# Private double half-buffers for the cached keys and values of a hybrid decoder layer, with a reordered start, seam and first merge

**Trace summary.** How to read it: one execution, slowest core, us unless ns; L and a number is a source line. 1 busy time by engine, 2 the same in 40 slices (tenths; PEclk the granted TensorE clock), 3 DMA queues, 4 the chain that set the end, 5 groups by cost and what they waited for, 6 DMA issues and landing times.

```text
span 1723.2 us, 29994 instructions; the slowest of 8 cores (1688.5 to 1723.2 us)
## 1 busy us (share of the span) xinstructions
PE 1376.9 (80%) x9074; PEld 707.2 (41%) x9074; DVE 1013.7 (59%) x1611; ACT 796.7 (46%) x1570; POOL 548.6 (32%) x759
## 2 busy tenths in 40 slices
PE   2888989777787888867887868689898778799994
PEld 1444545333333444423344334344343334355543
DVE  3566776463477678635377756654367675764343
ACT  2666665242256566522356555452245565452221
POOL 4123344211424144534223222343313222343201
PEclk9999999988899999989899989899999999899998
DMA  9798988864489799387748676837859558728654
GB/s 183 132 173 142 157 143 147 162 187 138 125 189 143 118 141 157 137 268 261 228 109 152 107 131 107 172 97 216 280 146 185 103 95 151 129 103 272 224 170 173
DMA packets 74006, 278.00 MB, mean 161 GB/s; under 512 B 13930, under 2 KB 21226, under 8 KB 52586
## 3 DMA queue, kind: packets, MB, share of 16 engines
q0 software_dynamic: 26752, 187.51, 55.3%
q1 hardware_dynamic: 47098, 88.57, 15.9%
HBM read 360.76 MB, written 54.43 MB: 241 GB/s over the span
## 4 chain that ended last, share of the span: by engine, by line
PE 42%; DMA 30%; DVE 9%; issue 8%; ACT 5%; POOL 2%; SPq 2%; DVEq 1%; ACTq 0%; POOLq 0%
PE psb L106 36%; DMA slab<-wcat 15%; DMA ssm_s<-s_h0n 5%; PE psb L105 4%; DMA s_xin<-spx 2%; PE psb L109 2%; DMA s_h0n<-sts 2%; DVE cacc L134 2%; SPq L156 2%; DMA nw_bc<-nw 1%; DMA xt<-xp 1%; DMA slab<-wb 1%; DMA s_cdg<-scd 1%; DVE xn L134 1%; ACT E L121 1%
## 5 line engine op out<-in xcount | busy, mean ns | idle before, releaser
L106 PE MATMUL psb<-hT,slab 128*128 128x512 bf16 x2560 | 618.9, 393 | 62.4 <-DVE gtmp L134 20.4
L106 PEld LDWEIGHTS psb<-hT,slab 128*128 128x128 bf16 x2560 | 251.6, 101 | 360.3 <-issue 111.5
L134 DVE SCALAR_TENSOR_TENSOR cacc<-cext,cwT,cacc 128x512 f32<-128x512 f32 x288 | 238.4, 835 | 25.2 <-ACT cext L121 4.3
L124 POOL TENSOR_TENSOR xdd<-xdt,ecd 128x512 bf16<-128x512 bf16 x64 | 70.0, 1094 | 384.1 <-DVE xdt L124 248.6
L106 PE MATMUL psb<-slab,hT 128*128 128x512 bf16 x512 | 129.6, 403 | 43.8 <-DMA slab<-wcat 33.2
L134 DVE SCALAR_TENSOR_TENSOR MT<-E,CBm 128x512 bf16<-128x512 f32 x128 | 99.5, 789 | 81.4 <-ACT E L121 81.0
L121 ACT ACTIVATE gt<-psb 128x512 f32<-128x512 f32 x96 | 56.5, 596 | 164.0 <-PE psb L106 164.0
L106 PE MATMUL psb<-ysT,slab 128*128 128x512 bf16 x512 | 116.0, 384 | 0.1
L124 DVE TENSOR_TENSOR s_h0n<-s_h0n,psb 128x512 f32<-128x512 f32 x64 | 43.4, 685 | 118.5 <-POOL s_h0n L124 74.7
L121 ACT ACTIVATE cacc<-psb,cbT,cwT 128x512 f32<-128x512 f32 x96 | 74.8, 779 | 82.6 <-PE psb L106 76.7
L124 POOL TENSOR_TENSOR s_h0n<-s_h0n,s_cdg 128x512 f32<-128x512 f32 x64 | 69.1, 1084 | 90.5 <-ACT s_h0b L121 90.1
(11 more groups left out here) (312 smaller groups left out, 2532.3 us busy)
## 6 DMA issues: line engine op xcount, KB each, us to landing
slab<-wcat POOLq DMA_DIRECT2D x84, 1024.0 KB, 15.2
slab<-wb POOLq DMA_DIRECT2D x62, 1024.0 KB, 7.3
wb<-wcat POOLq DMA_DIRECT2D x16, 1024.0 KB, 16.8
s_h0n<-sts SPq DMA_DIRECT2D x64, 256.0 KB, 6.1
ssm_s<-s_h0n SPq DMA_DIRECT2D x64, 256.0 KB, 6.8
xt<-xp SPq DMA_DIRECT2D x22, 512.0 KB, 8.0
slab<-ck POOLq DMA_DIRECT2D x8, 1024.0 KB, 14.0
slab<-cv POOLq DMA_DIRECT2D x8, 1024.0 KB, 12.6
```

The lines of the kernel that those rows point to most:

```text
L106: return self.e.matmul(out, lhsT=lhsT, rhs=rhs, start=start, stop=stop)
L124: return Dry() if self.e is None else self.e.tensor_tensor(out=out, in0=in0, in1=in1, op=op)
L134: return Dry() if self.e is None else self.e.scalar_tensor_tensor(out=out, in0=in0, scalar=scalar, in1=in1, op0=op0, op1=op1)
```

**Timings so far.**

| what | value |
|---|---|
| median of 3 runs | 1717.35 us (1716.17 to 1721.34) |
| profiled execution, its own time | 1724.75 us |
| its span, slowest core (3) | 1723.2 us |
| spans of the 8 cores | 1688.5 to 1723.2 us |
| mean granted TensorE clock by core | 0.926 to 0.936 |
| busy TensorE matmul / VectorE / ScalarE / GpSimd | 80% / 59% / 46% / 32% |
| DMA queue issued by GpSimd | 187.51 MB, 55.3% of 16 engines |
| DMA queue issued by SyncE | 88.57 MB, 15.9% of 16 engines |
| chain that ended last | PE 42%, DMA 30%, DVE 9%, issue 8%, ACT 5% |

**Reference program.**

```python
h = _rmsnorm(x, norm_w)
proj = jnp.einsum('bld,de->ble', h, w_in)
u_pool, z_pool, z_ssd, xbc, dt_raw, q, z_att, gate_logits = jnp.split(proj, _split_points(), axis=-1)
y_pool = _pool_mixer(pool_ext, pos0, w_pool_grp, pool_scale) * jax.nn.silu(z_pool)
xbc_c = jax.nn.silu(_causal_dwconv(conv_ext, conv_w, conv_b))
...
y_ssm, h_new = _ssd_scan(xs, dt, A, Bm, Cm, h0)
y_ssd = _rmsnorm(y_ssm * jax.nn.silu(z_ssd), ssd_norm_w)
y_att = _mem_attention(q, mem_k, mem_v) * jax.nn.silu(z_att)
gates = jax.nn.sigmoid(gate_logits)
merged = (gates[:, :, 0] * (y_pool @ w_pool_out)
          + gates[:, :, 1] * (y_ssd @ w_ssd_out)
          + gates[:, :, 2] * (y_att @ w_att_out))
x_out = x + merged @ w_out          # then a final RMSNorm
```

**Patch.** Four things are done at once. (1) Cached keys and values leave the slab ring: each unit is loaded as two halves of 128x2048 into two private buffers laid over an unused part of `ysT`. One unit is worked at the end of each of the slots 0 to 7; GpSimd issues the loads of unit m in slot m (unit 0 in the seam), once TensorE has finished unit m-1. The ring then holds weights alone. (2) In the first merge SyncE issues the selector rows of the sample and its next inputs ahead of the history rows and of the next tile's rows; the DRAM-to-DRAM copy of `pool_s` is issued at t = 1 instead of before t = 0. (3) In the seams the output product n of the tile before comes one conv block later on TensorE, ScalarE, VectorE and GpSimd. (4) At the start the first row block of x, then the norm weights, then the other blocks and the sample rows are issued first; the first slab load waits for `xr1_in`, the next three for the sample rows (`tail_in`); the roots of the first norms come before the rest of the constants.

```diff
-    CACHE = {t: {name: tuple(kv_ + str(m) for m in ms) for name, ms in (("QU0", (0, 1)), ("QU1", (2, 3)), ("X2", (4,)), ("QU2", (5, 6)), ("X3", (7,)))}
-             for t, kv_ in ((2, "K"), (3, "V"))}
...
-            for x in CACHE.get(t, {}).get(name, ()):
-                slab((x[0], int(x[1:])), int(x[1:]))
...
@@ pool_setup
-        load_slabs(e, 0)
         e.dma(dtw.a(0, [32, 8], [1, 32]), bass.AP(w_dt_d.h, 0, [[32, 128], [128 * 32, 8], [1, 32]])).then_inc(*mark("dtw_in", by=16))
...
+        pool_root(e, 0, 0)
+        pool_root(e, 0, 1)
+        e.wait_ge(*at("xr1_in", 0, 3))
+        load_slabs(e, 0)
+        for j in range(2, 4):
+            pool_root(e, 0, j)
+        e.wait_ge(*at("tail_in", "s", 0))
+        load_slabs(e, NSLAB - 1)
+        pool_root(e, "s", 0)
...
-        e.wait_ge(*at("xt1_in", 0, 1))
-        e.wait_ge(*at("xr1_in", 0, 3))
-        load_slabs(e, NSLAB - 1)
-        for j in range(4):
-            pool_root(e, 0, j)
-        pool_root(e, "s", 0)
@@ act_yT
-        if g == 3 and t == 2:
-            e.wait_ge(*at("pT_out"))
-        if g == 3 and t == 3:
-            e.wait_ge(*freed("vo", 7))
+        if g and t == 2:
+            e.wait_ge(*(at("pT_out") if g == 3 else filled("ks", 7)))
+        if g and t == 3:
+            e.wait_ge(*(freed("vo", 7) if g == 3 else filled("vo", 7)))
@@ pe_seam (act_seam, dve_seam and pool_seam alike, one block later)
-            if old and (n < 4 if not new else 1 <= n < 5):
-                pe_out(e, t - 1, n - 1 if new else n)
+            if old and (n < 4 if not new else 2 <= n < 6):
+                pe_out(e, t - 1, n - 2 if new else n)
@@ pool_seam, pool_slot
+        if t >= 2:
+            pool_cache(e, t, 0)
...
+        if t >= 2 and 1 <= s < 8:
+            pool_cache(e, t, s)
@@ pe_slot (act_slot, dve_slot alike; the calls at j == 0 and 1 go)
+        pe_cache(e, t, s)
@@
+    def pool_cache(e, t, m):
+
+        e.wait_ge(*(filled("ks" if t == 2 else "vo", m - 1) if m else filled("p", t - 1, 1, 7)))
+        for sub in range(2):
+            e.dma(sm.cb[sub].a(0), (ck_d if t == 2 else cv_d).a(m * 128 * 4096 + sub * 2048, [1, 2048])).then_inc(*mark("cb_in", t, m, by=16))
 
     def pe_sK(e, m):
-        key, sk = ("ks", m), ("K", m)
+        key = ("ks", m)
...
-        e.wait_ge(*slab_at(sk))
+        e.wait_ge(*at("cb_in", 2, m))
...
-                        i = e.mm(pf[b].a((h * 2 + mc) * 16 + sub * 8, [1, 8]), slab_of(sk).a(sub * 2048 + (h * 2 + dc) * 256 + mc * 128, [1, 128]),
+                        i = e.mm(pf[b].a((h * 2 + mc) * 16 + sub * 8, [1, 8]), sm.cb[sub].a((h * 2 + dc) * 256 + mc * 128, [1, 128]),
@@ sp_merge, t == 0
+            sp_s_sel(e)
+            sp_s_conv(e, 2)
+            sp_s_cdn(e)
+            for s in range(3, 6):
+                sp_s_conv(e, s)
+            sp_nextnorm(e, t, 0)
             sp_s_r(e)
-            sp_nextnorm(e, t, 0)
-            sp_s_sel(e)
-            sp_s_cdn(e)
-            for s in range(2, 6):
-                sp_s_conv(e, s)
@@ sp_program
+        sp_norm(e, 0, 0, xp_d, 0)
+        e.dma(nw_bc.a(0), bass.AP(nw_d.h, 0, [[0, 128], [1, 1024]])).then_inc(*mark("nw_in", 0, by=16))
+        for j in range(1, 4):
             sp_norm(e, 0, j, xp_d, j * 128)
-        e.dma(nw_bc.a(0), bass.AP(nw_d.h, 0, [[0, 128], [1, 1024]])).then_inc(*mark("nw_in", 0, by=16))
+        sp_norm(e, "s", 0, xs_d, 0)
         sp_setup(e)
-        sp_norm(e, "s", 0, xs_d, 0)
```

More of the change, by code:

```diff
@@ L384, in load_slabs @@
                 e.wait_ge(*filled(*slab_end.get(slab_list[n - NSLAB][0], ())))
[L385 to L394, removed]
+            src, row = wcat_d, index
+            row_ = SLABS.index(key[0]) - 18 if key[0] != "M" else -1
+            if row_ >= 0 and (key[1] or row_ >= 8):
+                src, row = wb_d, row_
+                e.wait_ge(*at("wb%d_out" % (row % 2), row))
+            e.dma(slabs[n % NSLAB].a(0), src.a(row * 128 * 4096, [1, 4096])).then_inc(*mark("slab%d_in" % (n % NSLAB), *key, by=16))
             loaded[0] = n + 1
@@ L1340, in act_seam @@
                     act_hT(e, "mem", n - 6, mhT, 256)
-            if old and (n < 4 if not new else 2 <= n < 6):
-                act_out(e, t - 1, n - 2 if new else n)
+            if old and (n < 4 if not new else 3 <= n < 7):
+                act_out(e, t - 1, n - 3 if new else n)
         if not new:
@@ L1380, in dve_seam @@
                     dve_norm(e, "mem", n - 4, mnw_bc, at("mnw_in"))
[L1381 to L1386, removed]
+            m = n - 1 if new else n
+            if old and 0 <= m < 4:
+                dve_out(e, t - 1, m)
+            if old and 1 <= m < 5:
+                dve_out_ms(e, t - 1, m - 1)
+            if old and 2 <= m < 6:
+                dve_out_norm(e, t - 1, m - 2)
         if not new:
@@ L1410, in pool_seam @@
                     next_slab(e, "BC0", t)
-            if old and 2 <= n < 6:
-                pool_out(e, t - 1, n - 2)
+            m = n - 1 if new else n
+            if old and 2 <= m < 6:
+                pool_out(e, t - 1, m - 2)
         if old:
@@ L1424, in pool_seam, with pe_cache, act_cache, dve_cache @@
         pool_xdd(e, t, 0)
[L1426 to L1441, removed]
+    def pe_cache(e, t, s):
+        if s < 8 and t == 2:
+            pe_sK(e, s)
+        if s < 8 and t == 3:
+            pe_sV(e, s)
+    def act_cache(e, t, s):
+        if s < 8 and t == 2:
+            act_sK(e, s)
+    def dve_cache(e, t, s):
+        if s < 8 and t == 3:
+            dve_sV(e, s)
     def pe_slot(e, t, g, j):
@@ L1466, in pe_slot @@
                 pe_ride(e, "QU%d" % g)
-            pe_cache(e, t, g, 0)
             if (t, g) == (2, 3):
@@ L1471, in pe_slot @@
             n = conv_group(g)
-            pe_cache(e, t, g, 1)
             pe_conv(e, t, n[0])
@@ L1480, in pe_slot @@
             pe_decay(e, t, s + 4, 1)
-            pe_cache(e, t, g, 2)
         elif j == 1:
@@ L1548, in act_slot @@
                 act_ride(e, "QU%d" % g)
-            act_cache(e, t, g, 0)
             if (t, g) == (2, 3):
@@ L1553, in act_slot @@
             n = conv_group(g)
-            act_cache(e, t, g, 1)
             act_tap3(e, t, n[0])
@@ L1563, in act_slot @@
             act_decay(e, t, s + 4, 1)
-            act_cache(e, t, g, 2)
         elif j == 1:
@@ L1622, in act_slot @@
                     act_silu(e, t, 15)
+        act_cache(e, t, s)
         act_ysq(e, t, s)
@@ L1642, in dve_slot @@
                 dve_cb(e, t, g + 1)
-            dve_cache(e, t, g, 0)
+            dve_cache(e, t, s)
             if (t, g) == (2, 3):
@@ L1649, in dve_slot @@
             dve_s_div(e)
-        if j == 1:
-            dve_cache(e, t, g, 1)
         if j == 1 and g < 3:
@@ L1658, in dve_slot @@
             dve_decay(e, t, s + 4, 1)
-            dve_cache(e, t, g, 2)
         elif j == 2:
@@ L1700, in pool_slot @@
             next_slab(e, "QU%d" % g, t)
-            pool_cache(e, t, g, 0)
-            pool_cache(e, t, g, 1)
             pool_window(e, t, g * 2)
         elif j == 2:
-            pool_cache(e, t, g, 2)
             if g < 3:
@@ L2146, in __init__ @@
             self.sT, self.p32, self.sza = [over("ysT", "s_" + n, 1024, F32, 12288) for n in ("sT", "p32", "sza")]
+            self.cb = [over("ysT", "s_cb%d" % i, 2048, BF16, 4096 * (i + 1)) for i in range(2)]
             self.pT, self.pTv, self.ast = over("ysT", "s_pT", 1024, BF16, 12288), over("yaT", "s_pTv", 1024, BF16, 6144), s_ast
@@ L2248, in pool_s_q @@
             e.dma(sm.qT.a(g * 256, [1, 256]), spx("QU%d" % g, 0, 256)).then_inc(*mark("qT_in", by=16))
-    def cache_units(g, pos):
-        return [m for m, at_ in enumerate(((0, 0), (0, 1), (1, 0), (1, 1), (1, 2), (2, 0), (2, 1), (2, 2))) if at_ == (g, pos)]
+    def pool_cache(e, t, m):
+        e.wait_ge(*(filled("ks" if t == 2 else "vo", m - 1) if m else filled("p", t - 1, 1, 7)))
+        for sub in range(2):
+            e.dma(sm.cb[sub].a(0), (ck_d if t == 2 else cv_d).a(m * 128 * 4096 + sub * 2048, [1, 2048])).then_inc(*mark("cb_in", t, m, by=16))
     def pe_sK(e, m):
-        key, sk = ("ks", m), ("K", m)
+        key = ("ks", m)
         b, room = claim(MMR, *key)
         e.wait_ge(*room)
-        e.wait_ge(*slab_at(sk))
+        e.wait_ge(*at("cb_in", 2, m))
         e.wait_ge(*at("qT_in"))
@@ L2263, in pe_sK @@
                     for dc in range(2):
-                        i = e.mm(pf[b].a((h * 2 + mc) * 16 + sub * 8, [1, 8]), slab_of(sk).a(sub * 2048 + (h * 2 + dc) * 256 + mc * 128, [1, 128]),
+                        i = e.mm(pf[b].a((h * 2 + mc) * 16 + sub * 8, [1, 8]), sm.cb[sub].a((h * 2 + dc) * 256 + mc * 128, [1, 128]),
                                  sm.qT.a((h * 2 + dc) * 128 + m * 16 + sub * 8, [1, 8]), sub + h + mc + dc == 0, dc == 1, shared=True)
         i.then_inc(*full(*key))
-        slab_end[sk] = key
     def act_sK(e, m):
@@ L2590, in pe_sV @@
     def pe_sV(e, m):
-        key, sk = ("vo", m), ("V", m)
+        key = ("vo", m)
```

(12 more changed lines are left out.)

**Outcome.** The edit cost 1.2% of the run time.

The changed kernel takes 1742.58 us (median of 4 runs; 1737.54 at the lowest) against 1719.34 us for the kernel before beside it. The ratio is 1.0121, with a 95% interval of 1.0077 to 1.0164: slower, by about 21 us. The forecast was 1691 us.

The account below looks back on a forecast made before the run. TensorE was taken as the busy engine, stopped by loads. Caches 34 + 8 - 21 = 21 us, plus 6 (start), 2 and 1, gave 30 us saved, 26 kept for load collisions: 1691 us, between 1670 and 1716 us.

Parts of the forecast that it names:

- 1.5 us of new waiting for each unit, 21 us in all: Slots of tiles 2 and 3: private buffers bring back about 1.5 us of waiting in each of 14 units, 21 us.
- the slot for 17 us: Tiles 2 and 3: cache units would come one slot apart, about 17 us by the prediction's estimate.
- near 19 us: Cache units in the kernel before: spacing read from units running from 936.9 to 1087.8 us.
- The rival that was named: Tiles 2 and 3: late loads make each of 14 units wait 5 us or more, 1735 us; slower given 0.11.
- 42 us saved: In the rival, the saving in cache and weight waits set against 70 us and up of new waits.
- 34 us of cache waits: Tiles 2 and 3: private buffers take away up to 34.0 us of TensorE's waits for cached keys and values.
- 8 us of weight waits: Weight slab waits on TensorE blamed on the shared ring's shorter look-ahead: another 8 us freed.
- 8 us, of which 6 stay: Start: first conv product begins near 31 us instead of 39.55 us; 8 us saved, of which 6 us survive.
- forecast 1 us: First merge: 1 us saved.
- forecast 2 us: Later output products cover part of the waits on the merge's last products: 2 us saved.
- 20.4 us of waits on the last products of a merge: TensorE's waits in the kernel before, 20.4 us, which the later output products were to cover in part.

**Why the prediction was wrong.**

**The main cause.** The kernel became slower because TensorE waited 78.1 us for cached keys and values (38.8 and 39.3 us, mean of the eight cores), where the kernel before waited 28.8 us for them. They come in eight units of 1 MB each, the keys in tile 2 and the values in tile 3, one unit for each of the slots 0 to 7. Two faults of issue order made these waits: two units of each tile were issued behind a batch of weight slabs (loads of 1 MB) in the one queue of GpSimd, and four others of each tile were issued 6 to 8 us after their buffers were free, with only the rest of the slot to land in. With the caches alone put back into the slab ring, the kernel takes 1703.96 us, 0.9884 of the kernel before, against 1.0121 for the full change. With the buffers kept and only the order of GpSimd's issues mended it takes 1692.22 us, 0.9838 of the kernel before. So neither the buffers nor the bytes were the loss; the moment and place of their issue were, for 2.8% of the time, about 49 us. With the order mended, 35.8 us of waits for these units stay, and whether that kernel beats the one with the caches in the ring is not shown.

**The step that failed: 1.5 us of new waiting for each unit, 21 us in all.** The prediction took the slot for 17 us, and expected a load issued some microseconds into it to be little late. Measured, the new waits are 78.1 us over 16 units, 4.9 us each. Three things were wrong in it:
- Slots 0 to 8 of tile 2 took 16.0 us each in the kernel before, near the assumed 17, but that mean holds waits and the long convolution slots. From slot 4 to slot 8 of tile 1, where no cache unit stands, it takes 45.8 us, 11.5 us a slot. The spacing of "near 19 us" between units that was set beside it is also off: from 936.9 to 1087.8 us eight units have seven intervals, of 21 us. A load that is issued 8 us into such a slot and lands 8 us later cannot be in time. For the keys, over the cores, from the end of the unit before: unit 1 issued after 8.0 us, landed 8.3 us later, TensorE waited 5.9 us; unit 5: 8.2, 8.6 and 6.2 us; units 2 and 3, in the long slots, did not wait at all.
- The first unit of each tile was counted as free, since it is issued in the seam. It was the dearest: four slab loads went into the queue in the 5 us ahead of it, it landed 30 us after its issue, and TensorE waited 13 us for it in each tile. Unit 4, behind three slab loads, took 15 to 16 us to land and cost 8 to 9 us. Put ahead of the slabs, these two units alone were worth 1.76%, about 30 us.
- The landing time of a load was read as a property of the load. It is 8 us for a cache unit with the queue empty and 30 us with four slabs ahead. On core 0 those four slabs landed one after the other, at 908.8, 916.7, 922.4 and 927.2 us, and the unit behind them at 932.1 us; issued ahead of them, the unit left no wait. The Trainium skill, page "DMA: Bandwidth & Descriptors", section "Two DMAs through the same engine are not ordered", says that within one queue of a DMA engine descriptors start in order, though they are pipelined. By that rule a small urgent load does not start before the large ones issued ahead of it; the order of these landings agrees.

**The rival that was named came true, close in number and partly by luck.** It was a 14 us landing after an issue 6 us into the slot, 5 us or more of waiting in each of 14 units, 70 us of waits against 42 us saved, and 1735 us. The changed kernel has 78.1 us of waits, 4.9 us a unit over all 16, and 1742.58 us. But the late loads landed after 8 to 10 us and not 14, the short slots are 11.5 us and not 17, and a third of the waits are at the two first units, 13 us each, which the rival left out. Its 42 us saved were too few, as was the gain of the small parts, and that made up for idle and busy time that it did not have (both below). It had been given a chance of 0.11; the slot lengths of tile 1, which stand in the same trace, spoke for more.

**What the ring gave up was under-counted.** The prediction freed 34 us of cache waits and 8 us of weight waits. With the caches in the ring and all else as changed, slots 0 to 12 of tiles 2 and 3 hold 27.3 us of waits for weight slabs (mean of the cores); with private buffers they hold none. The shorter look-ahead of the shared ring therefore cost some 27 us and not 8. The cache waits it freed were 28.6 us. So the buffers removed 56 us of load waits and brought 78. That is 22 us of the 41 us that the buffers cost. From slot 0 to slot 12 of the two tiles TensorE was idle 31 us longer than with the caches in the ring, and busy 8 us longer (mean of the cores), which makes up the 38 us that these slots grew. Beside the load waits it is above all the waits on ScalarE's convolution history (`chist`) that grew, from 2.1 to 12.4 us; why was not looked into.

**The waits cost more than their length.** In slots 0 to 8 of tile 2 on core 0 TensorE was busy for 103.3 us at a mean granted clock of 0.85, and for 99.1 us at 0.93 with the same work and the mended order. A clock of 0.85 over a stretch is a mix of its two levels, 1.2 and 2.4 GHz. The stretches with the 10.5 us wait for unit 0 and the 7.9 us wait for unit 4 show 0.79 and 0.73, and the stretch between them, from 953 to 988 us, 0.96 and 1.00:

```profile
900.00:935.00 35.00, 19.87 (x147) 11.42 (x147) 18.18 (x29) 14.81 (x32) 7.16 (x11) 0.79 0.89 167
...
953.00:971.00 18.00, 16.47 (x115) 8.06 (x116) 12.58 (x18) 10.90 (x21) 7.87 (x14) 0.96 0.72 128
971.00:988.00 17.00, 13.94 (x114) 7.25 (x114) 14.30 (x21) 9.65 (x20) 3.87 (x7) 1.00 0.59 95
988.00:1012.00 24.00, 14.20 (x112) 8.42 (x113) 9.52 (x18) 11.61 (x27) 3.90 (x7) 0.73 0.80 153
```

(The stretch, its length, then busy us and instructions of TensorE, its weight loads, VectorE, ScalarE and GpSimd, then the granted clock, the DMA share and GB/s.) The lower clock cost 4 us here; as a mean of the cores it is 5 us in each of the two tiles. The Trainium skill, page "TensorE: Matmul & The Clock Gate", Part 1, section "What's actually happening", puts it that "the default state is throttled, and activity releases the throttle"; by that rule a wait is paid twice, and the trace agrees with the two busy times above.

**The small parts were right in sign and too small in size, and one had the wrong cause.** The prediction gave 9 us to the start, the seams and the first merge; with the caches put back these parts gained 20 us.
- The start: the first convolution product began 7 us earlier on the slowest cores' pages and the first slot 6.4 us earlier. This was forecast (8 us, of which 6 stay). In the other kernels with the same start it is 3.5 to 6.5 us.
- The first merge: forecast 1 us, measured 12.9 us. SyncE's queue had 2 MB of rows and norm weights in front of the sample's small chained loads, and the wait on the gate row fell from 10.8 to 3.0 us on core 0. With the order alone taken back the stage took 9.7 us more, with the copy alone taken back 5.4 us more.
- The seams: forecast 2 us, measured 1.7, 2.9 and 2.9 us. The forecast took them from 20.4 us of waits on the last products of a merge, part of which the later output products should cover. But 19.8 of these 20.4 us (waits on VectorE's gate products) lie inside the first merge, at 343.5 and 434.9 us on the slowest core before, and on core 0 15.4 us of them are still there after the change. What shortened the seams is something else: waits for weight slabs of 2.8 to 3.5 us in each seam went, most likely because the output products now come a convolution block later, which no run tried alone; waits on ScalarE's decay tiles (2.4 us before, 4.0 us after) took a part back. That it is this part and not the ring rests on the seam of tile 1, where no cache unit is near, and on the run with the caches put back, where the seams stay at 46.6 to 47.3 us.

**What to carry to other kernels.**

A private buffer takes a load out of a ring, and with it the ring's look-ahead: one pair of buffers for one unit means that nothing is fetched while the unit waits for its place. Before such a change, take the shortest slot without its waits, and lay issue delay and landing time beside it; and read the issuing engine's order for what stands in the queue ahead of the load. Issue the urgent small loads before the batch that is not urgent, and before the issuing engine's own arithmetic.

**What the runs showed of the hardware.**

- The landing time of the same 1 MB load went from 8 us (queue empty) over 15 us (three slab loads issued 11 us ahead) and 25 us (three issued just ahead) to 30 us (four issued within the 5 us ahead). On core 0 the loads landed in the order of issue. The median of a kind of load says little when its place in the queue differs.
- Changing only the order of the issues, with nearly the same bytes (19.0 and 18.2 MB), raised the DMA share of the stretch from 0.73 to 0.86. The share of 0.73 beside load waits of 5 to 10 us pointed to the order, not to bandwidth.
- Stretches with a wait of 5.6 to 10.5 us on TensorE showed a granted clock of 0.73 to 0.80, against 0.96 to 1.00 in the stretch without one.
